# Seven block products instead of eight in the up projections of the last feed-forward

## What was changed

The reduction (even and odd tiles of the 1024 features) and the other two sides (gate and value weights; left and right 256 tokens) are cut in two, which gives a 2x2 by 2x2 block product. It is computed with seven block products of 256 columns instead of eight (Winograd's form of Strassen's scheme). GpSimd makes four sums of weight blocks per turn; four sums of activation blocks per pair of tiles are made once, in the output projection ahead, also on GpSimd, and split by ScalarE and VectorE. Seven weight blocks per turn are rounded and lowered instead of eight half items. The products land in four PSUM banks; ScalarE copies four intermediate results to SBUF, VectorE joins three half tiles and GpSimd one. The 1/rms of gate and value is then multiplied on by VectorE, in operations of its own. The blocks `merged` and `bias` now share their memory with the new tiles, and the 22 turns are unrolled instead of looped. Up and down phases of the other feed-forwards stay as they are.

```diff
+PAIRED = (3,)
+PRODUCTS = ("a11", "a12", "s2", "s1", "s3", "a22", "s4")
+
+
+def paired(phase):
+
+    return phase[0] == "up" and phase[1] in PAIRED
+
+
+def feeds_pairs(phase):
+
+    return phase == ("proj_out", 2) and 3 in PAIRED
...
+    if paired(phase):
+        return HALF, {"s_made": 4, "block_hi": 7, "block_split": 7, "product": 7,
+                      "copied": 4, "joined": 3, "value_half": 1, "gate_scaled": 1, "value_scaled": 1, "hid_hi": 1, "hid_ready": 1,
+                      "silu_ready": 1, "hid_ready_f32": 1}
...
+        with ExitStack() as mixing:
+            merged = mixing.enter_context(nc.sbuf_tensor("merged", [P, KT, T], F32))
+            bias = mixing.enter_context(nc.sbuf_tensor("bias", [P, 2, 5, T], F32))
+        t_hi, t_lo = sb("t_hi", [P, 3, 4, T // 2], F32R), sb("t_lo", [P, 3, 4, T // 2], F32R)
+        wx_hi, wx_lo = sb("wx_hi", [P, 12, P], F32R), sb("wx_lo", [P, 12, P], F32R)
+        sb("rest", [P, 96])
...
+        pair_raw = [[tiles_at(0), tiles_at(KT)], [raw[0][:, 0:KT, :], raw[1][:, 0:KT, :]]]
+        s_sums = {name: aux[:, (16 + 4 * j) * P:(20 + 4 * j) * P].rearrange("p (k m) -> p k m", k=4)
+                  for j, name in enumerate(("s1", "s2", "s4"))}
+        block_hi = [wx_hi[:, 0:4, :], wx_hi[:, 4:8, :], wx_hi[:, 8:12, :], w_hi[0][:, 0:4, :], w_hi[0][:, 4:8, :],
+                    w_hi[1][:, 0:4, :], w_hi[1][:, 4:8, :]]
+        block_lo = [wx_lo[:, 0:4, :], wx_lo[:, 4:8, :], wx_lo[:, 8:12, :], w_lo[0][:, 0:4, :], w_lo[0][:, 4:8, :],
+                    w_lo[1][:, 0:4, :], w_lo[1][:, 4:8, :]]
+        copies = [one_row[:, b * (T // 2):(b + 1) * (T // 2)] for one_row in [flat(kbuf[:, :, :])] for b in range(4)]
+        t_sums = [one_row[:, b * (T // 2):(b + 1) * (T // 2)] for one_row in [flat(kbuf[:, :, :])] for b in range(4)]
+
+        def block_source(name, r):
+
+            gate, value = (even_odd(x) for x in pair_raw[r % 2])
+            return {"a11": gate[:, 0], "a12": gate[:, 1], "s3": value[:, 0], "a22": value[:, 1]}.get(name, s_sums.get(name))
+
+        def moving_of(name, j, first, half):
+
+            if name in ("a11", "s1"):
+                c = first if name == "a11" else first + half
+                return [x[:, 2 * j, c:c + half] for x in (xn_hi, xn_lo)]
+            if name in ("a12", "s4"):
+                c = first if name == "a12" else first + half
+                return [x[:, 2 * j + 1, c:c + half] for x in (xn_hi, xn_lo)]
+            return [x[:, ("s2", "s3", "a22").index(name), j, 0:half] for x in (t_hi, t_lo)]
...
+                elif paired(ph):
+                    def pair_rows(r):
+
+                        if r == 0 and ph[2] == 0:
+                            sp.wait_ge(S["last_added"], n.at("last_added", 0))
+                        if r == 1:
+                            for s in range(2):
+                                sp.wait_ge(S[f"split{s}"], n.at(f"split{s}", 0))
+                        sp.wait_ge(S["block_split"], n.at("block_split", -7 if r >= 2 else -7 * r))
+                        for s in range(2):
+                            c = (ph[2] * HALF + r) * P + s * D_FF
+                            for first in (0, 4):
+                                sp.dma_start(pair_raw[r % 2][s][:, first:first + 4, :],
+                                             w_up[ph[1]][:, first:first + 4, c:c + P]).then_inc(
+                                                 S[f"{landings(r)[0]}{s}"], 16)
+                    for r in range(HALF):
+                        n.straight(r, pair_rows)
...
+            def sum_blocks(r, ahead):
+
+                done = 4 * ahead
+                gate, value = (even_odd(x) for x in pair_raw[r % 2])
+                kind, landed = landings(r)
+                for s in range(2):
+                    pool.wait_ge(S[f"{kind}{s}"], n.at(f"{kind}{s}", landed))
+                pool.wait_ge(S["block_split"], max(0, n.at("block_split", 7 * ahead - 3)))
+                pool.tensor_tensor(s_sums["s1"], value[:, 0], value[:, 1], ALU.add).then_inc(S["s_made"], 1)
+                pool.wait_ge(S["s_made"], n.at("s_made", done + 1))
+                pool.tensor_tensor(s_sums["s2"], s_sums["s1"], gate[:, 0], ALU.subtract).then_inc(S["s_made"], 1)
+                pool.tensor_tensor(value[:, 0], gate[:, 0], value[:, 0], ALU.subtract).then_inc(S["s_made"], 1)
+                pool.wait_ge(S["s_made"], n.at("s_made", done + 2))
+                pool.wait_ge(S["block_split"], n.at("block_split", 7 * ahead))
+                pool.tensor_tensor(s_sums["s4"], gate[:, 1], s_sums["s2"], ALU.subtract).then_inc(S["s_made"], 1)
...
+                    def join_value(r):
+
+                        half = (T - first) // 2
+                        pool.wait_ge(S["copied"], n.of("copied", r, 4))
+                        pool.wait_ge(S["hid_ready_f32"], n.of("hid_ready_f32", r, 0))
+                        pool.tensor_tensor(scaled[1][:, first + half:T], copies[2][:, 0:half], copies[3][:, 0:half],
+                                           ALU.add).then_inc(S["value_half"], 1)
+
+                    def pool_turn(r):
...
+                    def feed(i):
+
+                        z = [qbuf[:, s, META:T] for s in range(2)]
+                        t1, t2, t3, t4 = (x[:, 0:half] for x in t_sums)
+                        if i == 3:
+                            sum_blocks(0, 0)
+                        pool.wait_ge(S["z_ready"], n.at("z_ready", 1))
+                        pool.wait_ge(S["t_ready"], n.at("t_ready", 0))
+                        pool.tensor_tensor(t1, z[0][:, half:SEQ], z[0][:, 0:half], ALU.subtract).then_inc(S["t_made"], 1)
+                        add_square(i, 0)
+                        pool.wait_ge(S["z_ready"], n.at("z_ready", 2))
+                        pool.wait_ge(S["t_made"], n.at("t_made", 1))
+                        pool.tensor_tensor(t2, z[1][:, half:SEQ], t1, ALU.subtract).then_inc(S["t_made"], 1)
+                        pool.tensor_tensor(t3, z[1][:, half:SEQ], z[0][:, half:SEQ], ALU.subtract).then_inc(S["t_made"], 1)
+                        pool.wait_ge(S["t_made"], n.at("t_made", 2))
+                        pool.tensor_tensor(t4, z[1][:, 0:half], t2, ALU.subtract).then_inc(S["t_made"], 1)
+                        add_square(i, 1)
...
+            def pairs(ph, r):
+
+                first = META if columns_of(ph) == 1 else 0
+                half = (T - first) // 2
+                banks_of = (0, 1, 0, 2, 0, 3, 2)
+                for b, name in enumerate(PRODUCTS):
+                    pe.wait_ge(S["block_split"], n.of("block_split", r, b + 1))
+                    if name == "a11":
+                        pe.wait_ge(S["copied"], n.of("copied", r, 0))
+                    elif name == "a12":
+                        pe.wait_ge(S["joined"], n.of("joined", r, -2 if r else 0))
+                    elif name == "a22":
+                        pe.wait_ge(S["joined"], n.of("joined", r, -1 if r else 0))
+                    elif name == "s2":
+                        pe.wait_ge(S["copied"], n.of("copied", r, 1))
+                    elif name == "s1":
+                        pe.wait_ge(S["joined"], n.of("joined", r, 0))
+                    elif name == "s3":
+                        pe.wait_ge(S["copied"], n.of("copied", r, 2))
+                    elif name == "s4":
+                        pe.wait_ge(S["copied"], n.of("copied", r, 3))
+                    for j in range(4):
+                        if r == 0 and ph[2] == 0:
+                            if name in ("a11", "a12"):
+                                pe.wait_ge(S["xn_ready"], n.of("xn_ready", 0, 2 * j + (1 if name == "a11" else 2) - KT))
+                            elif name != "s4":
+                                made = {"s1": 1, "s2": 2, "s3": 3, "a22": 4}[name]
+                                pe.wait_ge(S["t_ready"], n.of("t_ready", 0, 4 * j + made - 4 * 4))
+                        x_hi, x_lo = moving_of(name, j, first, half)
+                        for w, x in ((block_hi, x_hi), (block_hi, x_lo), (block_lo, x_hi)):
+                            mm = pe.matmul(sco[:, banks_of[b], 0:half], w[b][:, j, :], x,
+                                           start=(name in ("a11", "a12", "s1", "a22") and j == 0 and w is block_hi and x is x_hi),
+                                           stop=(j == 3 and w is block_lo), skip_group_check=name in ("s2", "s3", "s4"))
+                    mm.then_inc(S["product"], 1)
+                    if name == "a22" and r == 0 and ph[2] == 0:
+                        pe.wait_ge(S["sq_added"], n.of("sq_added", 0, 0))
+                        pe.matmul(acc[:, 3, :], ones[:, :], square_sum[:, META:T], start=True, stop=True).then_inc(
+                            S["sq_used"], 1)
...
+            def block_rounded(j, r, ahead):
+
+                (kind, landed), name = landings(r), PRODUCTS[j]
+                if name in ("a11", "a12"):
+                    act.wait_ge(S[f"{kind}0"], n.at(f"{kind}0", landed))
```

(258 more changed lines are left out.)

26 lines of the change are left out of this document (20 added, 6 removed).

## The computation

```python
def rms_norm(x, g):
    xf = x.astype(jnp.float32)
    y = xf * lax.rsqrt(jnp.mean(xf * xf, axis=-1, keepdims=True) + EPS)
    return (y * g.astype(jnp.float32)).astype(x.dtype)

def swiglu(x, w_in, w_out):
    g, u = jnp.split(x @ w_in, 2, axis=-1)
    return (jax.nn.silu(g) * u) @ w_out
...
    for l in range(DEPTH):
        h = h + 0.5 * swiglu(rms_norm(h, norm_ffn1[l]), w_ffn1_in[l], w_ffn1_out[l])
        h = h + token_mixer(...)
        h = h + 0.5 * swiglu(rms_norm(h, norm_ffn2[l]), w_ffn2_in[l], w_ffn2_out[l])
    return rms_norm(h, final_norm)[:, N_META:]
```

## Where the time went without the edit

| | |
|---|---|
| median of 3 runs | 2275.52 us (2275.37 to 2279.98) |
| span of the profiled execution | 2277.5 us |
| TensorE busy (PE) | 2219.2 us, 97% |
| weight loads (PEld) | 1820.2 us, 80% |
| VectorE (DVE) | 1243.9 us, 55% |
| ScalarE (ACT) | 903.5 us, 40% |
| GpSimd (POOL) | 220.5 us, 10% |
| DMA queue of the data | 203.83 MB, 31.3% of 16 engines |

### One profiled run, no edit

One profiled execution on the slowest core, in us unless ns is written; L12 is line 12 of the kernel. 1 busy time (PEld: TensorE's weight loads), 2 busy tenths in 40 slices (PEclk: granted clock), 3 DMA queues, 4 the chain that ended last, 5 costly groups with the idle time before them and its releaser, 6 DMA issues.

```text
span 2277.5 us, 36049 instructions
## 1 busy us (share of the span) xinstructions
PE 2219.2 (97%) x12592; PEld 1820.2 (80%) x12592; DVE 1243.9 (55%) x2668; ACT 903.5 (40%) x1815; POOL 220.5 (10%) x201
## 2 busy tenths in 40 slices
PE   8999999999999999999999899999999999999998
PEld 6567766778888889999999777777777787888887
DVE  5779786467736745533442545544555655443442
ACT  5455445444414443322322444444444433322332
POOL 0100043310000031000001000111100130000001
PEclk9999999999999999999999999999999999999999
DMA  4111211235533342342233222243333233332332
GB/s 119 36 37 37 65 47 52 79 102 150 157 102 95 113 129 78 91 129 88 85 106 99 57 85 81 74 111 94 98 92 98 81 97 89 95 108 77 97 105 75
DMA packets 400393, 205.67 MB, mean 90 GB/s; under 512 B 68956, under 2 KB 393928, under 8 KB 400284
## 3 DMA queue, kind: packets, MB, share of 16 engines
q1 hardware_dynamic: 399365, 203.83, 31.3%
q10 hardware_dynamic: 919, 0.43, 0.1%
HBM read 201.94 MB, written 14.80 MB: 95 GB/s over the span
## 4 chain that ended last, share of the span: by engine, by line
PE 64%; issue 19%; DVE 4%; ACT 2%; POOL 1%; POOLq 0%; DVEq 0%; ACTq 0%
PE acc L1169 34%; PE acc L1474 16%; PE acc L1220 5%; PE sco L1509 2%; PE acc L1573 1%; PE acc L1569 1%; DVE w_lo L2272 1%; PE sco L1262 1%; PE sco L1549 1%; POOL vT L1095 1%; PE acc L1309 1%; PE acc L1549 0%; PE sco L1529 0%; PE acc L1296 0%; DVE bias L2260 0%
## 5 line engine op out<-in xcount | busy, mean ns | idle before, releaser
L1710 ACT ACTIVATE w_hi<-raw 128x512 fp32r<-128x512 f32 (+4 forms) x656 | 372.0, 614 | 694.4 <-PE acc L1169 661.2
L2272 DVE TENSOR_TENSOR w_lo<-raw,w_hi 128x512 fp32r<-128x512 f32 (+4 forms) x656 | 423.2, 685 | 143.8 <-ACT w_hi L1710 139.5
L1169 PE MATMUL acc<-xn_hi,w_hi 128*128 128x512 f32 (+1 forms) x1408 | 421.1, 340 | 2.1 <-DVE qbuf L2826 2.1
L1169 PE MATMUL acc<-xn_lo,w_hi 128*128 128x512 f32 (+1 forms) x1408 | 422.1, 340 | 0.0
L1169 PE MATMUL acc<-xn_hi,w_lo 128*128 128x512 f32 (+1 forms) x1408 | 420.3, 339 | 0.0
L1169 PEld LDWEIGHTS acc<-xn_hi,w_hi 128*128 128x128 f32 x1408 | 241.9, 188 | 35.8 <-DVE qbuf L2826 3.0
L1169 PEld LDWEIGHTS acc<-xn_lo,w_hi 128*128 128x128 f32 x1408 | 241.2, 188 | 31.2 <-issue 0.5
L1169 PEld LDWEIGHTS acc<-xn_hi,w_lo 128*128 128x128 f32 x1408 | 241.5, 188 | 30.0
L1169 PE MATMUL acc<-hid_lo,w_hi 128*128 128x512 f32 (+1 forms) x832 | 261.5, 349 | 0.0
L1169 PE MATMUL acc<-hid_hi,w_lo 128*128 128x512 f32 (+1 forms) x832 | 260.6, 348 | 0.0
L1169 PE MATMUL acc<-hid_hi,w_hi 128*128 128x512 f32 (+1 forms) x832 | 259.8, 347 | 0.8 <-DVE hid_lo L2768 0.8
(11 more groups left out here) (397 smaller groups left out, 3065.7 us busy)
## 6 DMA issues: line engine op xcount, KB each, us to landing
raw<-in_w_ffn_in SPq DMA_DIRECT2D x176, 256.0 KB, 3.0
raw<-in_w_in SPq DMA_DIRECT2D x118, 256.0 KB, 3.2
raw<-in_w_up SPq DMA_DIRECT2D x88, 256.0 KB, 3.0
raw<-in_w_ffn_out SPq DMA_DIRECT2D x32, 384.0 KB, 3.3
raw<-in_w_gate SPq DMA_DIRECT2D x48, 256.0 KB, 3.0
raw<-in_w_ffn_out SPq DMA_DIRECT2D x32, 320.0 KB, 3.7
raw<-in_w_out SPq DMA_DIRECT2D x32, 256.0 KB, 2.8
bias<-grids_dram SPq DMA_DIRECT2D x64, 128.0 KB, 2.9
```

What stands on the lines that cost most here:

```text
L1169: mm = pe.matmul(acc[0:m, 2 * slot + b, 0:size], w[slot][:, t, 0:m], x[:, place(t), c:c + size], start=(t == 0 and w is w_hi and x is xh), ...
L1710: act.activation(w_hi[slot][:, a:b, :], raw[slot][:, a:b, :], ACT.Copy).then_inc(S[f"hi_ready{slot}"], parts)
L2272: dve.tensor_tensor(w_lo[slot][:, a:b, :], raw[slot][:, a:b, :], w_hi[slot][:, a:b, :].bitcast(F32), ALU.subtract).then_inc(S[f"split{slot ...
```

## Expected

The prediction took TensorE to bound the last feed-forward's up projections: 25 us less for its matmuls, minus 8.5 us for stalls and the passes' starts and ends, gave 16.5 us gained and 2259 us, between 2250 and 2272.

## On the chip

The edit cost 1.1% of the run time.

The changed kernel takes 2301.22 us (median of 4 runs, 2299.56 to 2306.77) against 2276.28 us before (4 runs): ratio 1.011, 95% interval 1.0096 to 1.0124. It is slower by 25 us where 16.5 us less was forecast. The profiled execution has a span of 2298.0 us.

A forecast was written before the change was run, and what follows sets the result against it.

The forecast's parts named there:

- all fit, but VectorE at 88% in fixed order: Up projections, per turn: VectorE's 8.8 us, ScalarE's 7.1 and GpSimd's 6.5 each fit under TensorE's 9.95 us.
- 0.2 us of stalls a turn: Up projections: allowance for TensorE waiting within each of the 22 turns, 4.5 us in all.
- its rival, with 30% on every VectorE operation: Up projections: VectorE and GpSimd hinder each other, a turn takes 11.5 us, time about 2288 us; chance of slower 0.07.
- The chain in a turn: Up projections: from last product through gate join to second copy, ending at 5.75 us where TensorE wants bank 0 at 5.7.
- Matmul rate: Up projections: 1848 matmuls of 256 columns at 0.118 us take 219 us instead of 244, 25 us less.
- Starts and ends of the passes: Two up passes: 4 us lost, above all to sums of the hidden state that must follow the last output projection.

## Afterwards

### Why the prediction was wrong

**The main cause.** In the changed kernel a GpSimd sum that reads SBUF and a VectorE operation with both inputs in SBUF do not run at the same time; the later one waits. The four weight sums and the half join per turn make VectorE wait 2.7 us a turn (30.1 us over the 11 turns of the second pass, each VectorE operation counted above its undisturbed 0.68 or 0.41 us), in operations that TensorE waits for. With GpSimd's four sums cut down to 4 columns (called thin sums below) the kernel took 2260.35 us instead of 2301.22: these sums cost 41 us, and the two up phases of the profiled executions are 41.7 us shorter (230.0 against 271.7 us). The Trainium skill states this in "SBUF — State Buffer", section "Who interferes with whom": a VectorE instruction with two SBUF inputs contends with a GpSimd instruction that reads SBUF, not with one that only writes it. By the Trainium skill, "SBUF — State Buffer", section "Summary: rules for kernel authors", the second of the two to issue blocks until the first finishes. The traces agree on each point: the held operations end 0.55 us after the sum, with fills of zeros in place of the sums, 7.0 us a turn, no fill was seen to hold anything and the kernel took 2262.43 us, and a join with one input in PSUM kept its 0.41 us in the middle of a sum. VectorE's own load is not the cause: with the two multiplications by 1/rms cut to 4 columns and the sums whole, VectorE waited as long as before, on other operations, and the kernel took 2277.53 us.

**The step that failed** was "all fit, but VectorE at 88% in fixed order": each engine's work was summed by itself, as if it ran beside the others, and the sum of the times had nothing for GpSimd's hold on VectorE, only 0.2 us of stalls a turn. Measured, the hold is 2.7 us of VectorE's time a turn, and a turn of the second pass takes 11.7 us instead of 9.95. The time missed the forecast by 42 us, and the sums' cost of 41 us is nearly all of it. The prediction named the mechanism as its rival, with 30% on every VectorE operation, 11.5 us a turn and 2288 us, but gave the slower side 0.07. In the mean that is close (2.7 us on a list of 8.8), though the hold is really on some operations, up to 1.1 us at a time, and these were the ones in the chain. The trace before carried a hint: GpSimd's additions of 512 columns from 1850 us on had a mean of 1407 ns, but took 1.29 to 1.55 us singly, and those in the mixer ahead 1.29 to 2.27 us. A spread in an operation of fixed size asks who shares something with it.

**The chain in a turn was the right one.** I had the gate join, two multiplications, two low halves, the hidden product, two roundings and the second copy end at 5.75 us of the turn, where TensorE wants its bank at 5.7. In one turn of the changed kernel, begun at 1961.80, three of its VectorE operations are held, 2.6 us in all; the chain ends at 7.8 us, the fifth product starts at 8.0 us (1969.77), and TensorE had stood still for 2.06 us. With thin sums it fits: no wait in the second pass.

**Matmul rate: right.** Eleven turns without a wait took 109.4 us (thin sums), 9.95 us a turn and 0.118 us for each matmul of 256 columns, against 11.1 us a turn before; over 22 turns that is 218.8 instead of 244.6 us, 25.8 us less. I said 25.

**Starts and ends of the passes: too small.** I put 4 us on them, and 4.5 us on stalls in the turns. With thin sums the first pass took 11.2 us longer than the second (120.6 against 109.4), before it was 2.3 us. With thin sums TensorE stops there three times (from one start to the next): 1.9 us for the last tile's low part, 3.4 us in front of the third product (the trace names no releaser; the copy that it waits for, on ScalarE behind the split of the activation sums, ends 0.1 us before it), and in turn 1 for 3.0 us, when 1/rms (a reciprocal of 3.34 us on VectorE) comes in front of the gate. About 2 us more are matmuls after the second stop that start 0.21 instead of 0.12 us apart. So the starts cost 8.9 us more than before, not 4, and the 4.5 us of stalls in the turns did not occur: 25.8 less 8.9 is 16.9 us gained, and that kernel took 2260 us where I had forecast 2259 for the whole change. That these two agree is luck: one term was too small by about as much as the other was too large.

**The clock took a part that the prediction had not counted.** After some of the stops TensorE's granted clock fell to its lower level (1.2 of 2.4 GHz) for 3 us and more. In the two up phases of the changed kernel the stops themselves come to 43 us, counted from start to start (the profile's idle times, counted from the end of a matmul's record, give 38). Slower matmuls come to about 9 us on top, each counted over 0.119 us: about 7 at the lower level, and 2 in the first matmul after each stop, which takes 0.19 to 0.20 us at the full clock too. With thin sums the same two counts are 8 and 2 us. From the timeline after, a stop of 2.06 us and what follows it (matmuls of one kind, left out between):

```profile
1967.43 0.28 PE L1380 MATMUL sco<-xn_hi,w_lo 128*128 128x256 f32 x1
1969.77 0.35 PE L1380 MATMUL sco<-t_hi,w_hi 128*128 128x256 f32 x1 [2.06 <-ACT kbuf L1945]
...
1970.90 0.28 PE L1380 MATMUL sco<-t_hi,w_hi 128*128 128x256 f32 x1
1971.02 0.28 PE L1380 MATMUL sco<-t_lo,w_hi 128*128 128x256 f32 x1
...
1971.52 0.42 PE L1380 MATMUL sco<-t_lo,w_hi 128*128 128x256 f32 x1
1971.74 0.42 PE L1380 MATMUL sco<-t_hi,w_lo 128*128 128x256 f32 x1
```

Starts go from 0.12 to 0.21 us apart, and stay there until 1974.5; the granted clock of 1971.4 to 1974.5 is 0.50. Stops of 1.9 and 2.0 us at 2018 and 2148 us were followed by such a stretch too, but three of 2.7 to 2.8 us (at 1918, 1946 and 2198 us) were not, so the length of the stop alone does not decide it here. By these counts the sums' cost of 41 us is about 35 us of waiting and 7 us of slower matmuls, about 5 of them by the clock; what the clock alone is worth was not tried by itself.

**What stays open.** The half join also reads SBUF and stayed on GpSimd in all runs. By the timeline it accounts for about 3 of the 30 us of holds in the second pass of the changed kernel, and for 5.6 us with the sums on VectorE; no run moved it, so what it costs the kernel was not measured. A complete kernel that keeps the sums away from VectorE's chain was not looked for; the best complete one here, with the sums on VectorE, took 2277.23 us and only equals the kernel before.

### What to carry to other kernels

Work moved from VectorE to GpSimd need not be a relief when both read SBUF: here four sums of 1.3 to 1.7 us each on GpSimd cost more (11.7 us a turn) than the same sums done by VectorE itself (10.6 us). Before offloading, count VectorE's operations with two SBUF inputs and treat them and GpSimd's as one queue. To find such a clash in a trace, look for one operation of fixed size with two durations, and see whether the long ones end a fixed time after an instruction of another engine. And when a chain is found to end within 0.1 us of the point where it is wanted, the chance of the other side is set by what can lengthen one of its links, not by the mean load.

### What the runs showed of the hardware

- A VectorE addition or multiplication of 128x512 float32 from SBUF takes 0.68 us, but those without a wait between them start 0.60 us apart; a list of them is counted by starts.
- A held VectorE operation of 512 columns ended 0.54 to 0.56 us after the GpSimd instruction that held it (all 70 single ones in the up phases of the changed kernel). One of 4 columns was held too: 0.76 us in the mean against 0.15.
- VectorE additions of 256 columns with one input in PSUM took 0.41 to 0.43 us whatever GpSimd did (all 65).
- GpSimd needs 1.30 us for a float32 addition of 512 columns when undisturbed and 0.53 us for a fill of the same size (mean of 99, 528 ns), and fills do not hold VectorE.
